# Tiles of attention's first unit loaded ahead of the barrier, a new order of the first expert blocks, and a divided final norm, in an eight-core decoder trunk

### What does this kernel compute?

```python
def reference(x, mem, ...):
    x = x + hybrid_mixer(rmsnorm(x, norm_mix_g), w_in, ...)          # mLSTM (chunks of 128) and gated MLP
    x = x + memory_cross_attention(rmsnorm(x, norm_x_g), rmsnorm(mem, norm_mem_g), w_xq, w_xkv, w_xo)
    x = x + hierarchical_moe(rmsnorm(x, norm_moe_g), w_rg, b_rg, w_re, b_re, w1, w3, w2)
    return rmsnorm(x, norm_f_g)

def hierarchical_moe(xn, ...):
    # top-1 of 4 groups, then top-2 of its 8 experts; tokens sorted by expert, blocks of 128 rows
    ...
    hb = jax.nn.silu(xb @ w1[e]) * (xb @ w3[e])
    return hb @ w2[e]
    ...
    y = jnp.einsum('nk,nkd->nd', gate, y_assign)
```

### Which lines change?

Memory is laid out anew, so that `acc0`, `yin` and `bxn0` lie in tiles that the mixer no longer uses near its end. SyncE loads the first x and y chunks, `gx` and `Wxq` in front of barrier 0, and GpSimd does the first two chunks' additions there. At the start, `wsTf` and `bs8` are loaded later, `Wv` after the first group of x tiles, and the waits are split (`wif_in`, `wkv_in`). In attention, `query(u, 0)` goes in front of `scores(2v + 1)`; VectorE handles both choices k = 0, 1 of routing in one operation. The order of expert blocks becomes S0, O0, S1, S2, S3, S4, O1, O2, S5, O3, ...; expert 0 keeps its own slot (`own[:, 0:1]` is 1), the first index table also covers O0, and the second table is made by 32 products after block 2. In the final norm the multiplication by the row's factor goes to ScalarE and that by `gf` to GpSimd.

```diff
+                acc = [sb(pb, "acc0", [128, 2, D])]
+                yin = sb(pb, "yin", [128, D])
+                bxn = [sb(pb, "bxn0", [128, D], BF16)]
...
-            order = []
-            for i in range(NE + 2):
+            order = [("S", 0), ("O", 0), ("S", 1), ("S", 2), ("S", 3), ("S", 4), ("O", 1), ("O", 2)]
+            for i in range(5, NE + 2):
                 if i < NE:
                     order.append(("S", i))
-                if i >= 2:
-                    order.append(("O", i - 2))
+                order.append(("O", i - 2))
...
                 if 0 <= w:
                     attn_out(2 * w)
+                if u < 8:
+                    if u == 0:
+                        pe.wait_ge(main_in, 160 + 80)
+                    query(u, 0)
                 if 0 <= v < 8:
                     scores(2 * v + 1)
-                if u < 8:
-                    if u == 0:
-                        pe.wait_ge(main_in, 128 + 80)
-                    query(u, 0)
...
+            def table_rest():
+                pe.wait_ge(oneh, 8)
+                pe.wait_ge(ob_v, 3)
+                for i in range(32):
+                    ins = pe.matmul(table_bank(4), lhsT=loB[:, i, :], rhs=hiB[:, i // 8, i % 8, :], start=i == 0, stop=i == 31)
+                ins.then_inc(tab_ps, 1)
...
-                if n == 0:
-                    for b in range(4, 8):
-                        table_part(b)
                 down(n)
+                if n == 2:
+                    table_rest()
...
+                act.wait_ge(nrm_a, 2 * NCH + 4 * c + 3)
+                act.activation(out=xf(c), in_=xf(c), func=AF.Copy, scale=s[:, 2:3]).then_inc(nrm_a, 1)
...
-                for k in range(2):
-                    for dst, src in ((pk, posb[:]), (ek, biota[:, 0:NE].unsqueeze(1).to_broadcast([128, 4, NE])),
-                                     (gate2, ml2[:])):
-                        rstep_(dve.tensor_tensor(out=tmpd[:], in0=m01[k][:], in1=src, op=ALU.mult))
-                        rstep_(dve.tensor_reduce(out=dst[:, cs, k], in_=tmpd[:], axis=AX.X, op=ALU.add))
+                for dst, src in ((pk, posb[:].unsqueeze(1)), (ek, biota[:, 0:NE].unsqueeze(1).unsqueeze(1)),
+                                 (gate2, ml2[:].unsqueeze(1))):
+                    rstep_(dve.tensor_tensor(out=tmpd[:], in0=m01[:], in1=src.to_broadcast([128, 2, 4, NE]), op=ALU.mult))
+                    rstep_(dve.tensor_reduce(out=dst[:, cs, :].rearrange("p a b -> p b a"), in_=tmpd[:], axis=AX.X,
+                                             op=ALU.add))
...
-            make_indices(0, NE)
+            make_indices(0, NE + 1)
...
+            rstep_(dve.memset(own[:, 0:1], 1.0))
...
             dve.tensor_copy(out=idxWi[:], in_=ebf[:]).then_inc(dest_rdy, 1)
+            hidden(0)
...
+            hidden(1)
+            copy_down(0)
             for b in range(4, 8):
                 one_hot(b)
-                if b > 4:
-                    add_table(b - 1)
-            add_table(7)
-            make_indices(NE, NBLK)
...
+            hidden(2)
+            copy_down(1)
+            hidden(3)
+            copy_down(2)
+            add_table(4)
+            make_indices(NE + 1, NBLK)
...
-            for c in range(NCH + 1):
-                if c < NCH:
-                    add_rows(c)
-                if c:
-                    final_norm(c - 1)
+            for c in range(NCH):
+                add_rows(c)
...
-            pool.dma_start(out=Wv[:], in_=w_in_v[:, :, 2048:3072]).then_inc(wkv_in, 16)
             pool.wait_ge(setup, N_SETUP)
             pool.wait_ge(const_in, 16 * N_CONST)
-            for s in range(2):
-                for kc in range(8):
-                    scale_x(s, kc)
+            for kc in range(8):
+                scale_x(0, kc)
+            pool.wait_ge(wkv_in, 16)
+            pool.dma_start(out=Wv[:], in_=w_in_v[:, :, 2048:3072]).then_inc(wkv_in, 16)
+            for kc in range(8):
+                scale_x(1, kc)
...
-            barrier(pool, 0)
...
             for c in range(NCH):
+                if c == 2:
+                    barrier(pool, 0)
                 add_x(c)
                 gain_x(c)
...
+            gather_rows("O", 0)
+            pool.wait_ge(dn_ps, 2 * (place[("O", 0)] + 1))
+            gather_rows("S", NW)
+            load_weights(NW)
+            scatter_rows("S", 0)
+            scatter_rows("O", 0)
             pool.wait_ge(dest_rdy, 5)
-            gather_rows("O", 0)
-            for e in range(3, NE + 5):
...
+            gather_rows("O", 1)
+            for e in (1, 2):
+                pool.wait_ge(dn_ps, 2 * (place[("S", e)] + 1))
+                replace_weights(e)
+                gather_rows("O", e + 1)
+                scatter_rows("S", e)
+            for e in range(NW + 1, NE + 5):
+                pool.wait_ge(dn_ps, 2 * (place[("O", e - 5)] + 1))
...
+            for c in range(NCH):
+                pool.wait_ge(nrm_a, 2 * NCH + 4 * (c + 1))
+                pool.tensor_tensor(out=xf(c), in0=xf(c), in1=gf(), op=ALU.mult).then_inc(fnrm_v, 1)
...
-            barrier(sp, 0)
...
+            sp.wait_ge(h_mul, 64)
+            sp.wait_ge(g_pre, 64)
+            sp.wait_ge(x1_st[0], 16 * 2)
+            sp.wait_ge(x1_st[1], 16 * 2)
             load_x(0)
             load_y(0)
             sp.dma_start(out=gx[:], in_=gx_d).then_inc(y_in, 16)
             sp.wait_ge(wx_in, 64)
             for n in range(2):
                 sp.dma_start(out=Wxq[:, :, n * 512:(n + 1) * 512], in_=wst[18 + n]).then_inc(main_in, 16)
+            sp.wait_ge(x1_st[2], 16 * 2)
             load_y(1)
+            barrier(sp, 0)
             load_x(1)
```

More of the change, by code:

```diff
@@ L231, in build @@
             incl = sb(pbc, "incl", [128, 4, NE])
-            m01 = [sb(pbc, "m0", [128, 4, NE]), sb(pbc, "m1", [128, 4, NE])]
-            tmpd = sb(pbc, "tmpd", [128, 4, NE])
+            m01 = sb(pbc, "m01", [128, 2, 4, NE])
+            tmpd = sb(pbc, "tmpd", [128, 2, 4, NE])
             ones32 = sb(pbc, "ones32", [128, NE])
@@ L248, in build @@
             with pb:
-                Wxq = sb(pb, "Wxq", [128, 8, D], BF16)
+                acc = [sb(pb, "acc0", [128, 2, D])]
+                yin = sb(pb, "yin", [128, D])
+                bxn = [sb(pb, "bxn0", [128, D], BF16)]
+                acc += [sb(pb, "acc%d" % i, [128, 2, D]) for i in range(1, 4)]
                 Wxo = sb(pb, "Wxo", [128, 8, D], BF16)
@@ L269, in build @@
                 pexp = sbn(pb, "pexp", 2, [128, 4, 256])
-                pn = sbn(pb, "pn", 2, [128, D], BF16)
                 pT = sb(pb, "pT", [128, 8, 256], BF16)
                 aT = sb(pb, "aT", [128, 8, 256], BF16)
+                xn3b = sbn(pb, "xn3b", 2, [128, D], BF16)
+                Wxq = sb(pb, "Wxq", [128, 8, D], BF16)
+                gx = sb(pb, "gx", [128, D])
+                bxn += [sb(pb, "bxn1", [128, D], BF16)]
+                KT = sb(pb, "KT", [128, 8, 256], BF16)
+                pn = sbn(pb, "pn", 2, [128, D], BF16)
+                lg = sb(pb, "lg", [128, 4, 36])
                 ssy = sb(pb, "ssy", [128, 2])
                 lny = sb(pb, "lny", [128, 2])
-                xn3b = sbn(pb, "xn3b", 2, [128, D], BF16)
                 xTf = sbn(pb, "xTf", 2, [128, 8, 128])
@@ L280, in build @@
             rowO = sbn(pbc, "rowO", 3, [128, D], BF16)
[L281 to L297, removed]
             pc = ExitStack()
@@ L304, in build @@
                 stc = sbn(pc, "stc", 3, [128, 4])
-            order = []
-            for i in range(NE + 2):
+                cmp2 = sb(pc, "cmp2", [128, NE, NE])
+                blocks = sb(pc, "blocks", [128, NE])
+                own = sb(pc, "own", [128, NE])
+                free = sb(pc, "free", [128, NE])
+                frank = sb(pc, "frank", [128, NE])
+                freej = sb(pc, "freej", [128, NE])
+                pendb = sb(pc, "pendb", [128, NE])
+                pstart = sb(pc, "pstart", [128, NE])
+                posof = sb(pc, "posof", [128, NE])
+                ebf = sb(pc, "ebf", [128, NE])
+                inv = sb(pc, "inv", [128, NE])
+                psk = sb(pc, "psk", [128, NCH, 2])
+                dstf = sb(pc, "dstf", [128, NBLK])
+                tab2 = sb(pc, "tab2", [128, NBLK])
+                hiB = sb(pc, "hiB", [128, 4, 8, 2 * NBLK], BF16)
+            order = [("S", 0), ("O", 0), ("S", 1), ("S", 2), ("S", 3), ("S", 4), ("O", 1), ("O", 2)]
+            for i in range(5, NE + 2):
                 if i < NE:
                     order.append(("S", i))
-                if i >= 2:
-                    order.append(("O", i - 2))
+                order.append(("O", i - 2))
             place = {blk: n for n, blk in enumerate(order)}
@@ L339, in build @@
             sem("C_upd"), sem("kv_ps"), sem("s_ps"), sem("Cb_rdy"), sem("num_ps"), sem("wsP_rdy"), sem("svg_rdy"))
-        mix_ps, z_rdy, zT_ps, zT_rdy, out_ps, setup, wkv_in = (
```

(95 more changed lines are left out.)

10 lines of the change are left out of this document (removed).

### Where does the old version spend its time?

One profiled execution on the slowest core, in us unless ns is written; L12 is line 12 of the kernel. 1 busy time (PEld: TensorE's weight loads), 2 busy tenths in 40 slices (PEclk: granted clock), 3 DMA queues, 4 the chain that ended last, 5 costly groups with the idle time before them and its releaser, 6 DMA issues.

```text
span 2549.2 us, 43960 instructions; the slowest of 8 cores (2517.7 to 2549.2 us)
## 1 busy us (share of the span) xinstructions
PE 1773.5 (70%) x13168; PEld 1108.0 (43%) x13368; DVE 1217.3 (48%) x2494; ACT 1086.0 (43%) x1955; POOL 886.6 (35%) x1001
## 2 busy tenths in 40 slices
PE   0798888988887987978974786742666666556640
PEld 0354444544443443444432555532555555445530
DVE  0567666656657567477461466665111111111118
ACT  1577767656654554545542544510212221112214
POOL 3434434433242541640533323010434443444320
PEclk9899999989999999999986887875878888788875
DMA  8577676877422622523418532127599999999959
GB/s 176 136 149 149 150 172 142 158 152 225 158 103 80 228 99 96 190 96 116 149 63 252 155 112 71 50 76 137 110 180 177 185 186 189 192 192 182 205 173 342
DMA packets 142981, 391.99 MB, mean 154 GB/s; under 512 B 34458, under 2 KB 65562, under 8 KB 120480
## 3 DMA queue, kind: packets, MB, share of 16 engines
q0 software_dynamic: 72144, 160.55, 36.9%
q1 hardware_dynamic: 56784, 186.67, 21.8%
q10 hardware_dynamic: 13824, 41.95, 4.8%
HBM read 680.56 MB, written 87.03 MB: 301 GB/s over the span
## 4 chain that ended last, share of the span: by engine, by line
PE 31%; DMA 26%; DVE 16%; issue 13%; POOL 7%; ACT 4%; DVEq 1%; SPq 1%; ACTq 0%; POOLq 0%
PE bank L556 9%; DMA s_wring_<-w2r 8%; PE bank L536 6%; DMA s_wring<-w2r 6%; DVE s_cacc L1612 5%; PE bank L955 4%; DMA s_xTs<-xT_seq 4%; PE bank L662 2%; DMA s_yin<-x1s 2%; PE bank L836 2%; DMA s_rowS<-xn3d,s_row_i 1%; PE bank L969 1%; DVE s_Cm L1630 1%; PE bank L780 1%; POOL s_xTb L2159 1%
## 5 line engine op out<-in xcount | busy, mean ns | idle before, releaser
L1612 DVE SCALAR_TENSOR_TENSOR s_cacc<-s_pre,s_convw,s_cacc 128x512 f32<-128x512 f32 x480 | 369.6, 770 | 34.8 <-DVE s_cacc L1612 1.4
L556 PE MATMUL bank<-s_wsb,s_xTb 128*128 128x512 bf16 x1491 | 353.3, 384 | 35.0 <-DMA s_wsb<-wst 8.5
L2090 DVE TENSOR_TENSOR s_hgT<-bank,s_silu 128x512 bf16<-128x512 f32 x64 | 44.2, 692 | 530.6 <-PE bank L955 530.6
L2159 POOL TENSOR_SCALAR s_xTb<-s_xTs,s_gmix 128x512 bf16<-128x512 f32 x128 | 211.0, 1649 | 152.9 <-DMA s_xTs<-xT_seq 148.5
L955 PE MATMUL bank<-s_xbT,s_wring_ 128*128 128x128 bf16 x2304 | 165.8, 244 | 121.0 <-DMA s_wring_<-w2r 121.0
L556 PEld LDWEIGHTS bank<-s_wsb,s_xTb 128*128 128x128 bf16 x1536 | 146.5, 99 | 196.4 <-issue 49.1
L955 PE MATMUL bank<-s_xbT,s_wring 128*128 128x128 bf16 x1792 | 138.4, 253 | 121.8 <-DMA s_wring<-w2r 96.3
L955 PEld LDWEIGHTS bank<-s_xbT,s_wring_ 128*128 128x128 bf16 x2304 | 161.1, 111 | 123.2 <-issue 123.2
L1058 ACT ACTIVATE s_cacc<-s_pre,s_convb,s_convw 128x512 f32<-128x512 f32 x160 | 129.6, 810 | 169.0 <-DVE s_pre L1602 168.6
L536 PE MATMUL bank<-s_xTb,s_Wk 128*128 128x512 bf16 x736 | 190.7, 400 | 5.2 <-ACT s_mnT L1198 2.7
L556 PE MATMUL bank<-s_Wv,s_xTb 128*128 128x512 bf16 x746 | 183.9, 386 | 7.4 <-DVE s_pre L1602 5.7
(11 more groups left out here) (314 smaller groups left out, 3329.9 us busy)
## 6 DMA issues: line engine op xcount, KB each, us to landing
s_wsb<-wst SPq DMA_DIRECT2D x74, 1024.0 KB, 5.2
s_xt<-xseq ACTq DMA_DIRECT2D x64, 512.0 KB, 5.8
s_xTs<-xT_seq SPq DMA_DIRECT2D x128, 256.0 KB, 5.1
s_wring_<-w1r POOLq DMA_DIRECT2D x18, 1024.0 KB, 13.3
s_wring_<-w3r POOLq DMA_DIRECT2D x18, 1024.0 KB, 19.5
s_wring_<-w2r POOLq DMA_DIRECT2D x18, 1024.0 KB, 24.8
wst<-w_in POOLq DMA_DIRECT2D x16, 1024.0 KB, 15.8
s_wring<-yk SPq DMA_DIRECT2D x32, 512.0 KB, 12.9
```

The lines of the kernel that those rows point to most:

```text
L556: ins = pe.matmul(bk[:], lhsT=xin(s)[:, kc, c * 128:(c + 1) * 128], rhs=w[:, kc, off:off + 512], start=kc == 0, stop=kc == 7)
L1612: dve.scalar_tensor_tensor(out=cacc[n % 4][:], in0=pre[n % 4][:, j:j + 512], scalar=convw[:, ci, j:j + 1], in1=cacc[n % 4][:], op0=ALU.mul ...
L2159: pool.tensor_scalar(out=xin(s)[:, kc, :], in0=xTs[n % 2][:], scalar1=gmix[:, kc:kc + 1], scalar2=None, op0=ALU.mult).then_inc(xTb_rdy, 1)
```

### How long did it take before?

| | before |
|---|---|
| time, median of 3 runs | 2551.04 us |
| time of the profiled execution | 2550.28 us |
| its span (slowest core, core 4) | 2549.2 us |
| spans of the eight cores | 2517.7 to 2549.2 us |
| busy: TensorE, VectorE, ScalarE, GpSimd | 1773.5, 1217.3, 1086.0, 886.6 us |
| chain that ended last: TensorE, transfers, VectorE | 31%, 26%, 16% |

### Did it help?

New time over old: 1.0123, so slower.

The change made the kernel slower: 2583.73 us (median of 4 runs) against 2548.55 us, a ratio of 1.0123 with a 95% interval of 1.0085 to 1.0160. The forecast was 2501 us.

What follows compares the result with a forecast made beforehand. The prediction took four successive stretches with different limits, so gains add: 17 (attention entry) + 18 (experts) + 7 (start) + 6 (routing and swap) + 2 (final norm) = 50 us, giving 2501 us, range 2475 to 2527.

Steps and rivals of the forecast that it cites:

- exchange of query and scores: In attention: swapping the order of query and scores was claimed to gain 3 us.
- Way into attention: Entry of attention, behind TensorE's last mixer product: loads and first adds done before the barrier were to gain 17 us.
- The four terms that were to go: Entry of attention: gx 8.7, one add 2.35, y(1) 6.7 and one add 2.35 us leave the chain, 20 us.
- Routing and the rest of attention: In attention: merged routing operations, twice in a chain, were claimed to gain 3 us.
- First expert blocks: Start of the experts: first ring refill leaves near 1790 us, the next about 1840; 18 of 45 us stay.
- Start of the kernel: VectorE and GpSimd no longer wait for wsTf, Wv no longer competes with first x tiles; 7 us gained.
- The end: Final norm moved to ScalarE and GpSimd: stretch held by transfers (share 0.98), so only 2 us gained.
- The strongest contrary way that I named: Five S blocks and O1 idle transfer engines over 60 us more, early loads delay mixer's stores: about 2575 us; slower 0.03.

### Why was the prediction wrong?

**The main cause: the exchange of query and scores, forecast as a gain of 3 us, costs more than all the rest brings.** TensorE's first half of the query of unit u was put in front of the scores of chunk 2v + 1, and VectorE, which takes those scores before it scales chunk 2v, then kept TensorE waiting for the scaling. That exchange alone, made in the kernel before, took 2596.29 us, 1.44% over the kernel before; undoing it alone in the whole change took 2554.06 us, 0.35% under it. (Percentages are against the kernel before as measured again on the chip of that run, 2568.92 or 2564.33 us.) In attention (first output product to last router product, median of the cores) it is +29 us in one direction and −34 us in the other.

**The step that failed** is the word "swap" in "the swap of query and scores 3 us". No row or reason stood behind those 3 us. I read TensorE's order alone, and not what the other engines' programs have queued behind those scores. VectorE's program is in order: the maximum of chunk 2v + 1, then the scaling of chunk 2v, which has no need of it. Before, the scores of both chunks came first, VectorE did the maximum and the scaling, and the query of 5.9 us covered that time. After, the query comes first, VectorE waits 7.53 us for the scores, and TensorE then waits for the scaling: 32.7 us in all on the slowest core against 14.3 before. With the scaling put in front of the maximum on VectorE, and the query left where the change put it, this wait is 6.4 us, the stretch 272 us instead of 302, and the kernel takes 2553.32 us, 0.36% under the kernel before. With the exchange simply undone it is 0.35% under: even with its partner line the exchange brings nothing, so the 3 us did not come either.

**A second part of the same loss is TensorE's clock.** Its granted clock is 1.00 from 1598 to 1604 us, with the idle time of 3.16 us in it, and 0.50 from 1605 to 1607.9 us, behind it; the 16 products of attention's output there take 5.30 us. With no idle time in front of them they take 3.62 us at a granted clock of 1.00. The two levels are 1.2 and 2.4 GHz. On the slowest cores of the whole change and of the kernel with the exchange undone the stretch is 310.4 and 268.1 us. Of these 42 us, 20.5 are the wait for the scaling (32.7 against 12.2 us), 11.8 the 256 output products (462 against 416 ns on average), and some 10 the wait in front of the query and the scores, together 38.4 against 28.1 us.

**Way into attention: forecast 17 us, measured 15 us** (79.2 to 64.4 us). The four terms that were to go, gx, two adds and one transfer of y (20.1 us), did go in front of the barrier, and the third y, issued behind x(1), KT and Wxo, takes 12.07 us where it took 9.95. That the size came out is in part luck: on the slowest cores the chain now also holds one more transfer and add (7.1 us) and lost the softmax at its end (6.8 us), neither of which was foreseen. The forecast also read five transfers of y in the old chain, which has five adds but four such transfers; the sum does not use it.

**Routing and the rest of attention: forecast 3 us.** With the query order undone the stretch is 267 to 270 us in three kernels, against 277.5 before, though on another chip. The six merged operations take 3.16 us (1698.01 to 1701.17) where twelve took 4.7, so merging explains 1.6 us for each batch; what the rest of the 7 to 10 us comes from was not tried separately.

**First expert blocks: forecast 18 us, measured nothing.** With the new order the stretch from the first to the last up product is 689.3 us against 687.5; with the old order put back in an otherwise equal kernel it is 686.9 against 687.0, and the kernel takes 2541.28 us instead of 2545.41. I had seen that the second refill of the weight ring must wait for O1, now the seventh block, and put it at 72 us behind the first up product (1840 less 1768). It left at 78 us. That is 6 us later than forecast. The old kernel's first refill left at 66 us and took 21.6 us, so the figure to set against 78 is 88 us, which leaves 9 us, not 16 to 20. And the refills then took longer, which the forecast put at nothing: 26 of them took 21.9 us each (from 1868.18 to the up product that waits for the last of them, at 2437.75) against 21.7 us for 27 before (1834.67 to 2419.70), another 6 us. The 3 us that remain are less than the cores differ among themselves.

**Start of the kernel: forecast 7 us, measured nothing** (1340.5 and 1340.8 us to the last mixer product). VectorE and GpSimd do start some 3 us sooner, and TensorE's wait for the first scaled tiles falls from 55.3 to 45.5 us. But GpSimd's first 20 scalings still wait 28.9 us for x tiles, and TensorE now waits 12.9 us for Wv, which it did not wait for before. That wait is the step that the forecast left out: it counted only what the later load of Wv would free. In three kernels that keep the new start and ran on one chip this stretch was 1348.6 to 1350.5 us, where the old start had 1343.6 us on that chip. Whether the new start costs something is left open.

**The end: forecast a gain of 2 us, measured a loss of 11** (85.3 to 96.7 us). That transfers hold the stretch, as the forecast put it, is true after the change of its first half only: their share is 1.00 from 2500 to 2540 us and 0.57 from 2540 to 2580. The step that failed is that work given to GpSimd was taken to cost VectorE nothing: its sum of two arrays in SBUF went from 1282 to 2224 ns on average, and up to 3.37 us, beside GpSimd's product of 2.34 to 3.00 us. With the product back on VectorE, in a kernel with the query order undone, the sums take 1282 ns again, the end 84.1 us instead of 96.6, and the kernel 2545.41 us instead of 2554.06. In the Trainium skill, "SBUF — State Buffer", section "Who interferes with whom", an operation of VectorE with two inputs in SBUF contends with a GpSimd operation that reads SBUF, and the ports that the two share are an exclusive lock. This case's trace agrees: the longest sum is 1.28 us and 2.09 us more, less than one product of GpSimd (2.34 us or more).

**The total.** By stage medians: 15 us gained, 24 + 11 us lost, 2 us lost in the experts: 22 us, and the medians of the cores' spans differ by 22.9 us (2534.5 and 2557.4). The metric is the slowest core, and there the spans differ by 32.5 us (2549.2 and 2581.7): the slowest core after the change has 310.4 us in attention where the median is 301.6. With the exchange, the divided norm and the block order all undone, the kernel takes 2541.28 us, 0.89% under the kernel before. By an estimate from that ratio, what is left of the change, the early loads and the merged routing above all, brings 23 us. The strongest contrary way that I named, idle transfer engines behind five blocks, was not the one that came: its gap is there (1830 to 1870 us, with a transfer share of 0.20 and 0.10), but it only ate the gain.

### What carries over to other kernels?

When two pieces of work change places on one engine, follow each of their results into the other engines' programs: the first waiter there holds up everything queued behind it, needed or not. Here the same exchange downstream, one line on VectorE, was worth 1.6% of the kernel, and even so brought no more than leaving both orders alone. The row to look at first is the one that shows which wait the moved work was covering.

Work taken from VectorE and given to GpSimd need not be a relief when both read the same memory at the same time; count the slower sums, not the removed operations. And a first transfer that starts earlier was worth nothing here, since the second one did not.

### What did the runs show of the hardware?

- A VectorE operation of 128x2 elements takes 0.23 us (L1856 at 1600.60 us) when GpSimd is idle and 1.87 us when a GpSimd operation of 2.34 us runs. VectorE and then GpSimd, after:

```profile
1586.66 1.87 DVE L1856 TENSOR_SCALAR s_snm<-s_smx,s_rs 128x2 f32<-128x2 f32 x1
...
1589.23 1.85 DVE L1856 TENSOR_SCALAR s_snm<-s_smx,s_rs 128x2 f32<-128x2 f32 x1
```

```profile
1586.17 2.34 POOL L2276 TENSOR_TENSOR s_acc<-s_acc,s_yin 128x1024 f32<-128x1024 f32 x1 [0.80 <-DMA s_yin<-x1s]
1588.71 2.34 POOL L2283 TENSOR_TENSOR s_bxn<-s_acc,s_gx 128x1024 bf16<-128x1024 f32 x1 [0.20 <-POOL s_acc L2276]
```

  Both of VectorE's operations end when GpSimd's does (1588.53 and 1588.51; 1591.08 and 1591.05 us), while the maximum L1853 between them, which reads a bank, takes its usual 0.68 us. These small operations are in attention's chain, so GpSimd's additions lengthen it, before (1.84 us at 1541.17 us) and after.
- Behind an idle time of 3.16 us on TensorE the granted clock fell from 1.00 to 0.50 (the levels of 2.4 and 1.2 GHz), about 1 us after its products had begun again, and 16 products of 512 columns took 5.30 us instead of 3.62. Behind a wait of 9.99 us the query's 32 products took 5.67 us instead of 3.66, with a granted clock of 0.50 from 1593.6 to 1597.6 us.
